# Two transformer blocks on one core: a residual row squared as soon as it is made, y loaded a stage earlier, stores and semaphore clearing moved to the load queue's engine

### What does this kernel compute?

```python
def second_block(x, ...):
    h = rmsnorm(x, norm_mix_pre)
    z, xbc, dt_raw, q, k, v = jnp.split(h @ w_in, IN_OFFSETS, axis=-1)
    y_ssm = ssd_mixer(z, xbc, dt_raw, ...)      # conv, scan, gate with silu(z), rmsnorm
    y_attn = window_attention_2(q, k, v, attn_sink)
    mix = jnp.concatenate([y_ssm, y_attn], axis=-1) @ w_out
    x = x + rmsnorm(mix, norm_mix_post)
    h = rmsnorm(x, norm_mlp_pre)
    f = jnp.square(jax.nn.relu(h @ w_up)) @ w_down      # 1024 -> 4096 -> 1024
    return x + rmsnorm(f, norm_mlp_post)
```

### What does the change do?

In the last stage, a row's second square (x_norm) comes right after its own first one (mix_norm), and no longer after the next row's. The first row's transposed halves are split after two of the first eight weights; the gains of the three norms are waited for each by itself. In the MLP, the evacuation of the product before stands after two weight conversions and no longer after three. The loads of y for the attention's half are issued in the third projection (g3), after its sixth weight; the stores of `part` are issued by SyncE and no longer by ScalarE. The semaphores of the stages up to ga are cleared by SyncE during the convolution, and the block of clearing ahead of the last stage is gone.

```diff
-def gemm_stage(nc, sem, name, mem, ring_kb, jobs, psum, pool_jobs=None):
+def gemm_stage(nc, sem, name, mem, ring_kb, jobs, psum, pool_jobs=None, load_more=None):
...
                     sp.dma_start(dst, src).then_inc(w_in[n % RAW], 16)
+                if load_more and n == RAW + 2:
+                    load_more(sp)
...
             @block.gpsimd
...
-def conv_stage(nc, sem, mem, C, xraw, xT, psum2, kb, part_out):
+def conv_stage(nc, sem, mem, C, xraw, xT, psum2, kb, part_out, old):
...
         @block.sync
         def _(sp):
             sp.wait_ge(part_out, 16 * NT)
+            for s in old:
+                sp.sem_clear(s)
...
         @block.vector
         def _(dve):
...
-def attn_part_stage(nc, sem, mem, wo, scr_yT, part_dram, psum, a_kb, w_kb, part_kb, part_out):
+def attn_part_stage(nc, sem, mem, wo, ya, y_in, part_dram, psum, a_kb, w_kb, part_kb, part_out):
...
     A = [mem.at("yaT", a_kb + 32 * i, [P, KT, SEQ], F32R) for i in range(2)]
-    ya = mem.at("yaraw", a_kb + 32, [P, KT, SEQ], F32)
     part = mem.at("part", part_kb, [P, NT, DM], F32)
...
                     w.release(0, k) if c else None) for k in range(KT)])
-    y_in, y_hi, y_lo = [sem(f"ga_yin{k}") for k in range(KT)], sem("ga_yhi"), sem("ga_ylo")
+    y_hi, y_lo = sem("ga_yhi"), sem("ga_ylo")
     act_out, dve_out = sem("ga_aout"), sem("ga_dout")
...
         @block.sync
         def _(sp):
-            for k in range(KT):
-                sp.dma_start(ya[:, k, :], scr_yT[:, k, :]).then_inc(y_in[k], 16)
-                w.load(sp, k)
-            for n in w.steps(1):
+            for n in range(2 * KT):
                 w.load(sp, n)
+            for t in range(NT):
+                sp.wait_ge(act_out, NT // 2 + t // 2 + 1)
+                sp.wait_ge(dve_out, NT // 2 + t // 2 + t % 2)
+                sp.dma_start(part_dram[tile(t), :], part[:, t, :]).then_inc(part_out, 16)
...
         @block.scalar
         def _(act):
             def take(c):
...
                     w.wait_acc(act, c, t)
+                    act.wait_ge(y_lo, KT)
                     nc.scalar.activation(part[:, t, half_cols(c)], psum[t][:], ACT.Copy).then_inc(act_out, 1)
...
             for k in range(KT):
-                act.wait_ge(y_in[k], 16)
+                if k == 0:
+                    act.wait_ge(y_in, 16 * KT)
                 nc.scalar.activation(A[0][:, k, :], ya[:, k, :], ACT.Copy).then_inc(y_hi, 1)
...
             take(1)
-            for t in range(NT):
-                act.wait_ge(dve_out, NT // 2 + t // 2 + t % 2)
-                act.wait_ge(act_out, NT // 2 + t // 2 + 1)
-                act.dma_start(part_dram[tile(t), :], part[:, t, :]).then_inc(part_out, 16)
...
         @block.vector
         def _(dve):
             def take(c):
...
                     w.wait_acc(dve, c, t)
+                    dve.wait_ge(y_hi, KT)
                     nc.vector.tensor_copy(part[:, t, half_cols(c)], psum[t][:]).then_inc(dve_out, 1)
...
                                                   sem("q_mrow"), sem("q_x2"))
+    gm_in, gx_in = sem("q_gmin"), sem("q_gxin")
     x_sq, x_root, x_rec, x_row = sem("q_xsq"), sem("q_xroot"), sem("q_xrec"), sem("q_xrow")
...
                 w.load(sp, n)
-            sp.dma_start(g_mix[:], a["norm_mix_post_2"][0].partition_broadcast(P)).then_inc(g_in, 16)
-            sp.dma_start(g_mlp[:], a["norm_mlp_pre_2"][0].partition_broadcast(P)).then_inc(g_in, 16)
+            sp.dma_start(g_mix[:], a["norm_mix_post_2"][0].partition_broadcast(P)).then_inc(gm_in, 16)
+            sp.dma_start(g_mlp[:], a["norm_mlp_pre_2"][0].partition_broadcast(P)).then_inc(gx_in, 16)
             for i in range(4):
...
             def mix_norm(t):
                 act.wait_ge(mixed, NT + t + 1)
-                act.wait_ge(y_sq if t == 0 else x_sq if t >= 2 else m_sq, NT if t == 0 else t - 1 if t >= 2 else 1)
-                if t >= 2:
-                    act.wait_ge(m_sq, t)
+                if t == 0:
+                    act.wait_ge(y_sq, NT)
+                else:
+                    act.wait_ge(x_sq, t)
                 square(y[:, t, :], 2, t, m_sq)
...
             def x_norm(t):
                 act.wait_ge(x2_done, t + 1)
-                act.wait_ge(m_sq, min(t + 2, NT))
-                if t:
-                    act.wait_ge(x_sq, t)
+                act.wait_ge(m_sq, t + 1)
                 square(y[:, t, :], 4, t, x_sq)
...
             y_norm(0)
-            for n in w.steps(0):
+            for n in range(2):
+                w.high(act, n)
+            high(0, t1, hi1)
+            for n in range(2, KT):
                 w.high(act, n)
...
                     y_norm(t + 1)
-                high(t, t1, hi1)
+                if t >= 1:
+                    high(t, t1, hi1)
                 w.high(act, KT + t)
...
                 w.high(act, w.first[J0] + t)
-                if t >= 1:
-                    x_norm(t - 1)
-            x_norm(NT - 1)
+                x_norm(t)
             for t in range(NT - 3, NT):
...
                 for k, n in enumerate(w.steps(j)):
-                    if k == 3:
+                    if k == 2:
                         take(j - 1)
...
             def y_rows(t):
...
                 if t == 0:
-                    dve.wait_ge(g_in, 16 * 3)
+                    dve.wait_ge(g_in, 16)
                 normed(y[:, t, :], y[:, t, :], 0, t, g_ssm, y_row)
...
             def low(t, hi, lo):
...
             def residual(t):
                 reciprocal(2, t, (m_root, t + 1), m_rec)
+                if t == 0:
+                    dve.wait_ge(gm_in, 16)
                 normed(y[:, t, :], y[:, t, :], 2, t, g_mix, m_row)
...
             def x_rows(t):
                 reciprocal(4, t, (x_root, t + 1), x_rec)
+                if t == 0:
+                    dve.wait_ge(gx_in, 16)
                 if t >= 2:
...
             gate(1)
-            for n in range(4):
+            y_rows(0)
+            for n in range(2):
                 w.low(dve, n)
-            y_rows(0)
-            for n in range(4, KT):
+            low(0, hi1, lo1)
+            for n in range(2, KT):
                 w.low(dve, n)
...
                     y_rows(t + 1)
-                low(t, hi1, lo1)
+                if t >= 1:
+                    low(t, hi1, lo1)
                 w.low(dve, KT + t)
...
                 for k, n in enumerate(w.steps(j)):
-                    if k == 3:
+                    if k == 2:
                         take(j - 1)
...
     z_job = lambda j, col: Job(hT, KT, [(w_view(w, col, 512), 0)], 512, True, act=take_z(j), frees=lambda t: "act")
+    ya = mem.at("yaraw", 49, [P, KT, SEQ], F32)
+    y_in = sem("ga_yin")
+
+    def load_y(sp):
+        for k in range(KT):
+            sp.dma_start(ya[:, k, :], scr_yT[:, k, :]).then_inc(y_in, 16)
+
     gemm_stage(nc, sem, "g3", mem, 153,
                [cols_job(lambda j: xraw[:, j, 2:2 + SEQ], 4 * i, C_XBC + 512 * i, 1.0) for i in range(3)]
-               + [z_job(3, C_Z), z_job(4, C_Z + 512)], psum, pool_jobs=pool_jobs)
+               + [z_job(3, C_Z), z_job(4, C_Z + 512)], psum, pool_jobs=pool_jobs, load_more=load_y)
     xT = mem.at("xT", 89, [P, XBC_TILES, SEQ], F32)
     part_out = sem("part_out")
-    attn_part_stage(nc, sem, mem, a["w_out_2"][0], scr_yT, part_dram, psum, 89, 153, 49, part_out)
-    conv_stage(nc, sem, mem, C, xraw, xT, [big[:, 1024 * i:1024 * (i + 1)] for i in range(4)], 137, part_out)
+    attn_part_stage(nc, sem, mem, a["w_out_2"][0], ya, y_in, part_dram, psum, 89, 153, 49, part_out)
+    old = [s for s in used if s is not part_out]
+    conv_stage(nc, sem, mem, C, xraw, xT, [big[:, 1024 * i:1024 * (i + 1)] for i in range(4)], 137, part_out, old)
+    for s in old:
+        nc.release_semaphore(s)
+        used.remove(s)
...
-    end_part(nc, used)
     mix_mlp_stage(nc, sem, mem, a, C, y, scr_z, part_dram, x1_dram, x2_dram, out[0], big, S["out"])
```

### What did one profiled run look like?

The page is one execution under the profiler, slowest core; times in us unless marked ns, Lnnn a source line. Parts: engine busy times, 40 slices in busy tenths (PEclk is TensorE's granted clock), DMA queues, the critical chain, the costliest instruction groups (busy, mean ns, idle before and its releaser), DMA issues. The chain is left out here.

```text
span 3173.1 us, 35508 instructions
## 1 busy us (share of the span) xinstructions
PE 2703.5 (85%) x13168; PEld 2190.5 (69%) x13168; DVE 1451.6 (46%) x3307; ACT 1019.5 (32%) x2250; POOL 235.7 (7%) x240
## 2 busy tenths in 40 slices
PE   3999966799956575798989989799597999999998
PEld 2888855677945564687658868477175787777877
DVE  3111167756788841315871121765765312322234
ACT  3112133344664321315861131444133212222132
POOL 1000011000020001101110010033600000000000
PEclk9999976799988877899999999899898999999999
DMA  2112210000000032110011140100142111111113
GB/s 87 47 50 73 62 55 1 1 1 1 1 1 1 15 135 71 43 43 17 24 44 47 50 153 32 45 1 1 68 151 92 40 56 48 47 47 44 50 44 139
DMA packets 102651, 153.10 MB, mean 48 GB/s; under 512 B 35024, under 2 KB 49488, under 8 KB 102480
## 3 DMA queue, kind: packets, MB, share of 16 engines
q1 hardware_dynamic: 94160, 121.47, 12.4%
q0 software_dynamic: 4864, 16.78, 1.3%
q10 hardware_dynamic: 3456, 12.58, 1.0%
HBM read 121.44 MB, written 29.36 MB: 48 GB/s over the span
## 5 line engine op out<-in xcount | busy, mean ns | idle before, releaser
L2276 PE MATMUL banks<-mhT,mmwhi 128*128 128x512 f32 x1024 | 319.4, 394 | 10.6 <-ACT qsq L2584 6.8
L2267 PE MATMUL banks<-mmwhi,fT 128*128 128x512 f32 x1024 | 319.3, 394 | 8.6 <-ACT qsq L2584 8.5
L379 PE MATMUL banks<-g1whi,hT 128*128 128x512 f32 (+1 forms) x1024 | 302.8, 379 | 5.7 <-DVE g1wlo L345 5.7
L2252 DVE TENSOR_TENSOR mmwlo<-mmwraw,mmwhi 128x512 fp32r<-128x512 f32 x144 | 98.8, 691 | 430.3 <-ACT mmwhi L2248 429.7
L2248 ACT ACTIVATE mmwhi<-mmwraw 128x512 fp32r<-128x512 f32 x144 | 90.8, 631 | 461.9 <-DMA mmwraw<-in_w_down 236.5
L2276 PEld LDWEIGHTS banks<-mhT,mmwhi 128*128 128x128 f32 x1024 | 192.9, 189 | 54.2 <-ACT qsq L2584 10.7
L2267 PEld LDWEIGHTS banks<-mmwhi,fT 128*128 128x128 f32 x1024 | 192.9, 189 | 53.2 <-ACT qsq L2584 13.8
L379 PEld LDWEIGHTS banks<-g1whi,hT 128*128 128x128 f32 x1024 | 189.9, 189 | 41.4 <-DVE g1wlo L345 6.1
L2267 PE MATMUL banks<-mmwlo,fT 128*128 128x512 f32 x512 | 200.5, 392 | 0.0
L2276 PE MATMUL banks<-mhT,mmwlo 128*128 128x512 f32 x512 | 200.5, 392 | 0.0
L379 PE MATMUL banks<-g1wlo,hT 128*128 128x512 f32 (+1 forms) x512 | 194.1, 379 | 0.0
(11 more groups left out here) (451 smaller groups left out, 5813.9 us busy)
## 6 DMA issues: line engine op xcount, KB each, us to landing
mmwraw<-in_w_up SPq DMA_DIRECT2D x64, 256.0 KB, 2.7
mmwraw<-in_w_down SPq DMA_DIRECT2D x64, 256.0 KB, 2.6
g1raw<-in_w_in SPq DMA_DIRECT2D x56, 256.0 KB, 2.6
g3raw<-in_w_in SPq DMA_DIRECT2D x40, 256.0 KB, 2.6
qx<-x_scratch SPq DMA_DIRECT2D x16, 512.0 KB, 6.5
xt<-in_x SPq DMA_DIRECT2D x8, 512.0 KB, 6.8
z_scratch<-zst POOLq DMA_DIRECT2D x16, 256.0 KB, 2.6
cw<-in_cmp_w SPq DMA_DIRECT2D x2, 2048.0 KB, 9.7
```

Source lines behind the costliest of these rows:

```text
L379: last = nc.tensor.matmul(out, l, r, start=(k == 0 and i == 0), stop=(k == job.nk - 1 and i == 2))
L2252: self.nc.vector.tensor_tensor(self.lo[n][:], self.raw[n][:], f32(self.hi[n][:]), ALU.subtract)\
L2267: ins = self.nc.tensor.matmul(out, l, r[:], start=k == 0 and i == 0, stop=k == self.nk[j] - 1 and i == 2)
L2276: ins = self.nc.tensor.matmul(out, l[:, col], r, start=k == 0 and i == 0, stop=k == self.nk[j] - 1 and i == 2)
```

### What were the times without the change?

| | before |
|---|---|
| time, median of 3 (lowest, highest) | 3170.89 us (3168.8 to 3171.55) |
| profiled execution: time, span | 3174.86 us, 3173.1 us |
| busy share: TensorE, weight load, VectorE, ScalarE | 85%, 69%, 46%, 32% |
| mean granted TensorE clock, in shares of full speed | 0.92 |
| wait of ScalarE for y ahead of the first `yaT` | 9.06 us, until 1889.63 us |
| issue of the eight stores of `part` on ScalarE's queue | 7.70 us from 1980.88 us |
| last scan instruction ends, first load of the last stage is issued | 2276.99 us, 2284.08 us |
| second pass of the output projection: first addition, last low part of a weight | 2364.90 us, 2442.13 us |

### What did the forecast say?

Where the change weighs most, a relay between VectorE and ScalarE was taken as the bound, not TensorE's rate or transfers. Gains of 27 + 11 + 6.5 + 4 + 4 = 52.5 us gave 3118 us, range 3107 to 3133 us.

### What happened to the run time?

Run time went down by 1.6%.

| | before | after |
|---|---|---|
| time, median (lowest, highest) | 3170.86 us (3168.8 to 3171.55) | 3118.78 us (3118.35 to 3120.43) |
| ratio to before, 95% interval | | 0.9838 (0.9821 to 0.9855) |
| profiled execution: time, span | 3174.86 us, 3173.1 us | 3118.35 us, 3116.6 us |
| mean granted TensorE clock | 0.92 | 0.923 |

The medians lie 52.1 us apart. The profiled execution of before was 4 us above its median, so the two traces lie 56.5 us apart; 2.0 us of that had come up by the first evacuation of z's second half, 1.7 us of it before the third projection began and so ahead of the change. Between landmarks that both traces have, it goes as follows.

What follows compares the result with a forecast made beforehand.

Steps and rivals of the forecast that it cites:

- The relay of the second pass: Mixing projection's second pass: without the previous row's square and ScalarE conversion in the chain, about 78 to 51 us, 27 us gained.
- The hand-overs from an up-projection in the MLP: MLP, seven hand-overs: evacuating one weight earlier takes a weight load out, about 1.6 us each, 11 us in all.
- Clearing the semaphores beside the convolution: Between scan and mixing: of 7.1 us without work while semaphores are cleared, about 6.5 us go.
- The attention half's start, with y loaded a stage earlier: Attention part's start: 9.06 us of ScalarE waiting for y loses about 4 us.
- The stores of the attention half, issued by SyncE: Attention part: 7.70 us of store issues, moved to the load queue beside the last evacuations, lose about 4 us.
- The first row ahead of the weights: Last stage: brings nearly nothing, as the gating of the third row follows a late transfer.
- The way to a slower kernel: Third projection: y ahead of weights at 48 GB/s stalls TensorE 60 us, giving 3178 us; slower had chance 0.02.

### Why the prediction held, and which of its terms missed

The total was forecast as 3118 us and measured as 3118.78 us. That it came within 1 us is luck: two terms of the sum missed, one in each direction, and nearly cancelled. By the traces the MLP gave 7.8 us more than its term and the attention half 7.4 us less than its two.

- **The relay of the second pass (27 us forecast): right, and the main cause.** A row's additions followed each other at the pace of a chain between VectorE and ScalarE, which held the previous row's square. With that order alone changed, the kernel before went from 3168.92 to 3138.45 us, and the pass from 77.84 to 51.29 us. The forecast step of 6.9 us was measured as 6.69 us; the second and third, forecast as 5.6 us, took 5.9 us, as the row's own second square stands in their chain. One effect that the forecast left out came with it: TensorE, which had been granted a clock of 0.84 while it waited in this pass, was granted 1.00, and the products right behind the pass were 2.9 us shorter too.
- **The hand-overs from an up-projection in the MLP (evacuating one weight earlier, 11 us forecast): right in kind, too small.** Seven of them went from some 12.9 to 11.1 us, 12.8 us in all, close to the 1.6 us each of the forecast. But the MLP lost 18.8 us. The rest is TensorE's clock: two of four blocks of 363 products had taken 84.2 us behind the longer hand-over, at 0.98, and all four took 82.6 us, at 1.00 (3.1 us); 2.9 us came from the first products behind the faster pass. With the evacuation alone put back, three of four blocks took 84.1 to 84.2 us again and the kernel 3134.49 us. The term priced only the hand-over itself, in which TensorE waited some 2.2 us and then 0.93 us, and not what those waits did to the clock behind it.
- **Clearing the semaphores beside the convolution (6.5 us forecast): right.** 6.8 us by the traces, from 7.09 to 0.27 us between the scan and the last stage; with the clearing alone put back, the pause there was 6.59 us again, no stage from the attention half to the scan changed its length, and the kernel took 3124.24 us.
- **The attention half's start, with y loaded a stage earlier (4 us forecast): the step that failed.** The start came only 2.6 us sooner, as two waits stood behind the wait for y, 4.57 us for the end of the stage before and 2.44 us for the first weight. Then more than that was given back: the attention half's products took 1.0 us longer (their first 8 us at a granted clock of 0.66 instead of 0.79), convolution and preparation 1.0 us, and the decay stage of the scan 138.5 instead of 135.2 us, with TensorE at half clock (0.50, which is 1.2 GHz) for some 7 us longer at its head. With only the y loads put back into the attention stage, the stretch from z's evacuation to the end of the scan took 398.81 us instead of 402.02 us and the kernel 3112.52 us: a term that was forecast to gain 4 us cost some 3 us. That the loads' place does this is shown; by which pause of TensorE is open.
- **The stores of the attention half, issued by SyncE (4 us forecast): right.** The pause ahead of the convolution went from 7.60 to 3.96 us. With only the stores put back it was 7.6 us again, the same stretch took 405.40 us, 3.4 us more than in the changed kernel, and the kernel 3119.05 us. With loads and stores both put back, the stretch took 402.57 us and the kernel 3116.16 us, a ratio of 0.9836 to before, where the changed kernel has 0.9838: both together were worth 0.6 us. The intervals of these times overlap; it is the traces that tell the kernels apart.
- **The first row ahead of the weights (forecast: nearly nothing): about right.** The gating of the third row still followed its late transfer, 19.5 us after the stage's first load where it was 19.9 us. The stretch from that load to the second pass went from 80.82 to 79.09 us, but it was 79.30 us, too, with the order of the squares alone changed and the first row as before.
- **The way to a slower kernel, 4 MB of y ahead of the third projection's weights,** did not come about. ScalarE waited for that projection's weights 7.0 us in all before and 7.2 us after. The last of y landed 13.6 us after its first load was issued (1658.9 to 1672.5 us), a stretch in which 377 GB/s were moved and not the 48 GB/s of the profile's mean.

The Trainium skill, on its page "Perfetto Trace Analysis", section "Optimization Strategies", tells the reader to keep TensorE busy and, where it waits, to work on the engines that block it. The relay bears this out, with a pass of 51 us in place of 78 us. The y loads do not: they shortened TensorE's wait ahead of the attention half by about 2 us and the time did not fall.

On its page "TensorE: Matmul & The Clock Gate", section "HAM oscillation — how this bites in real kernels", the Trainium skill says that waits between bursts of products bring TensorE back to half clock, so that the next burst starts slowly. The traces agree for the second pass, 0.84 before and 1.00 after. Beside it, these runs showed that an earlier start of one stage can be followed by a longer time at half clock in a later one, as in the decay stage.

### What carries over to other kernels?

Where two engines hand a row to and fro, list what stands between two marks in the chain of waits, and ask of each piece whether this row needs it; work for the previous row may run in the same engine's slack, ahead or beside. Price a pause in front of TensorE by the pause and by the clock granted behind it, and look for both in the trace after. A gain at one place is only a gain once the landmarks behind it have moved by as much: a table of stretches between landmarks shows in which stage it is given back, and a kernel with that one part put back shows whether it is the part's doing.

### What did the runs show of the hardware that was not expected?

TensorE's clock made a difference of 3 us in a part of the kernel that the change does not touch. In the decay stage the same products ran at 0.50 or at 0.83 in the stage's second 8 us, according to whether y had been loaded in the third projection (from 1658.93 us on) or only inside the attention stage (from 1885.09 us on in the kernel before); it was so in all eight profiles. The first 8 us of the attention half's products split in the same way: a granted clock of 0.65 to 0.66 where y was loaded early, of 0.76 to 0.79 where it was loaded late, so that part of an earlier start was lost at half clock.

Waits of TensorE of at most about 1 us each could be enough for slower products behind them. In the MLP, a hand-over of some 13 us, with two or three waits of 2.0 to 2.4 us in all, was followed by slower products (84.2 instead of 82.6 us for 363) in two of four cases in the kernel before, and in three of four in each of two other kernels with that hand-over. A hand-over of 11.1 us with one wait of 0.93 us never was, in the five kernels here that have it.
